# Linear heads' roots and inverses moved behind the key stream, output product split by readiness, page table loaded on GpSimd's queue

**Trace summary.** One profiled execution on the slowest core, in us unless ns is written; L12 is line 12 of the kernel. 1 busy time (PEld: TensorE's weight loads), 2 busy tenths in 40 slices (PEclk: granted clock), 3 DMA queues, 4 the chain that ended last, 5 costly groups with the idle time before them and its releaser, 6 DMA issues.

```text
span 3294.4 us, 45923 instructions
## 1 busy us (share of the span) xinstructions
PE 2987.7 (91%) x16542; PEld 2431.1 (74%) x16542; DVE 1525.0 (46%) x2818; ACT 671.9 (20%) x1265; POOL 172.9 (5%) x201
## 2 busy tenths in 40 slices
PE   4999999997787889999979999999878889899996
PEld 3888877887765468888768888788776556688885
DVE  4444445435556344445354453453455552544534
ACT  1111001223355311110011100122343541111000
POOL 2000000000032100000000000000002320000000
PEclk7999999999898899999989999999888989999998
DMA  6432121220057723222232222222103675232121
GB/s 153 114 85 80 56 85 52 76 68 13 29 180 218 218 77 90 77 74 60 71 102 79 78 59 83 61 76 64 55 0 122 195 215 164 65 88 78 54 78 63
DMA packets 365169, 301.07 MB, mean 91 GB/s; under 512 B 20946, under 2 KB 336556, under 8 KB 364850
## 3 DMA queue, kind: packets, MB, share of 16 engines
q1 hardware_dynamic: 340060, 213.88, 23.3%
q0 software_dynamic: 24960, 85.21, 8.2%
HBM read 287.20 MB, written 14.45 MB: 92 GB/s over the span
## 4 chain that ended last, share of the span: by engine, by line
PE 83%; DVE 6%; ACT 3%; issue 2%; DMA 2%; DVEq 2%; SPq 1%; ACTq 0%; POOL 0%; POOLq 0%
PE banks L686 30%; PE banks L742 17%; PE banks L798 13%; PE banks L709 5%; PE banks L1208 4%; PE banks L653 3%; PE banks L872 2%; PE banks L880 2%; PE banks L884 1%; DVE normed_or_mixed L1624 1%; PE banks L1039 1%; PE banks L1103 1%; DMA arena<-in_cache_v,layer_cache_rows 1%; PE banks L818 1%; DMA arena<-in_cache_win_v 1%
## 5 line engine op out<-in xcount | busy, mean ns | idle before, releaser
L798 PE MATMUL banks<-normed_or_mixed,weight_slots 128*128 128x272 f32 x1792 | 418.4, 396 | 10.5 <-DVE normed_or_mixed L1624 10.5
L798 PEld LDWEIGHTS banks<-normed_or_mixed,weight_slots 128*128 128x128 f32 x1792 | 343.7, 192 | 83.6 <-DVE normed_or_mixed L1624 12.1
L686 PE MATMUL banks<-arena 128*128 128x272 f32 x1408 | 345.2, 399 | 15.0 <-DVE arena L1649 15.0
L686 PE MATMUL banks<-normed_or_mixed,arena 128*128 128x272 f32 x1408 | 337.0, 392 | 0.0
L686 PEld LDWEIGHTS banks<-arena 128*128 128x128 f32 x1408 | 272.4, 194 | 75.1 <-DVE arena L1649 17.7
L686 PEld LDWEIGHTS banks<-normed_or_mixed,arena 128*128 128x128 f32 x1408 | 267.6, 190 | 55.1
L1266 ACT ACTIVATE hidden_or_projected<-banks 128x1024 f32<-128x1024 f32 (+4 forms) x160 | 137.1, 864 | 237.4 <-PE banks L653 158.4
L742 PE MATMUL banks<-hidden_or_projected,keys_values_by_token 128*128 128x272 f32 x704 | 177.0, 392 | 0.0
L742 PE MATMUL banks<-arena,keys_values_by_token 128*128 128x272 f32 x704 | 169.2, 392 | 0.0
L742 PE MATMUL banks<-hidden_or_projected,weight_slots 128*128 128x272 f32 x704 | 169.2, 392 | 0.0
L653 PE MATMUL banks<-constants,hidden_or_projected 128*128 128x128 f32 (+2 forms) x880 | 136.0, 307 | 27.7 <-DMA hidden_or_projected<-in_x_sample 11.6
(11 more groups left out here) (372 smaller groups left out, 4356.9 us busy)
## 6 DMA issues: line engine op xcount, KB each, us to landing
weight_slots<-in_w_down SPq DMA_DIRECT2D x128, 256.0 KB
weight_slots<-in_w_in SPq DMA_DIRECT2D x28, 1024.0 KB
keys_values_by_token<-in_w_gate SPq DMA_DIRECT2D x48, 512.0 KB, 5.1
keys_values_by_token<-in_w_up SPq DMA_DIRECT2D x48, 512.0 KB, 5.1
weight_slots<-in_w_gate SPq DMA_DIRECT2D x40, 512.0 KB, 5.0
weight_slots<-in_w_up SPq DMA_DIRECT2D x40, 512.0 KB, 5.1
hidden_or_projected<-in_cache_win_k SPq DMA_DIRECT2D x112, 128.0 KB, 5.0
weight_slots<-in_w_down SPq DMA_DIRECT2D x64, 192.0 KB
```

The source lines that it names most:

```text
L686: mm = pe.matmul(ps[:, bank, 0:HALF], weights[:, k, :], acts[:, k, :], start=first and k == 0, stop=k == 3, skip_group_check=True)
L798: mm = pe.matmul(half(bank + 2 * u, h), wslot[:, slot, at:at + 128], hT[:, k, h * HALF:(h + 1) * HALF], start=k == 0, stop=k == KD - 1)
```

**Old kernel.**

| what | value |
|---|---|
| median of 3 runs (lowest to highest) | 3297.02 us (3292.99 to 3300.78) |
| the profiled execution: its own time; its span | 3296.06 us; 3294.4 us |
| mean granted TensorE clock | 0.943 of full speed |
| busy: PE, DVE, ACT, POOL | 2987.7, 1525.0, 671.9, 172.9 us |
| chain that ended last: PE, DVE, ACT, DMA | 83%, 6%, 3%, 2% of the span |
| PE busy in 983 to 1042, 1042 to 1107, 1107 to 1143 us (key stream and its end, first layer) | 42.93 of 59, 53.68 of 65, 29.29 of 36 us |
| output product of the first layer (L1208), 256 matmuls on the chain from 1143.61 us | 59.94 us |
| product behind each inverse of the linear heads (L2055) | 0.73 us |

**Reference program.**

```python
for l in range(DEPTH):                                   # DEPTH = 2, D_MODEL = 1024
    xp = xp + half_ffn(xp, norm_ffn1[l], w1_gate[l], w1_up[l], w1_down[l]); xs = ...
    ...
    xp = xp + mix_p @ w_out[l]; xs = xs + mix_s @ w_out[l]
    xp = xp + half_ffn(xp, norm_ffn2[l], ...); xs = ...

# mix = concat[A | B | C], 512 + 256 + 256 columns
o_a, s = gated_delta_rule(q, k, v, g, beta, s0)                        # A, linear heads, 4 x 128
o_a = rms_norm(o_a, a_norm_w) * silu(a_z)
o_b = dilated attention over the window cache, 4 heads of 64           # B
k_past = pool_k[page_table]; v_past = pool_v[page_table]               # C, paged cache of 2048 keys
o_c = (softmax(q1 k) - lam * softmax(q2 k)) @ v
o_c = rms_norm(o_c, c_norm_w) * (1 - lam_init)
```

**Change tried.** The page table and `ba_weights` are loaded on GpSimd's queue, once the norm columns are out (`setup_ev` 6), and the row numbers are worked out in each layer ahead of the projection. The square root of the linear heads comes after the exponential of heads B, behind the stream; the inverses of tiles 0 and 1 come behind that, those of tiles 2 and 3 behind the heads C. The output product of the first two column blocks takes tiles 0, 1, 6, 7, then 2, 3, then 4, 5, and waits for each group by itself.

```diff
@@ sync @@
-            for l in range(DEPTH):
-                ld(all_ba[:, l], A["w_in"][l, :, BA_COL:BC_COL].rearrange("(k p) n -> p k n", p=128), "in_lam")
-            for pg in range(4):
-                src = bass.AP(tensor=A["page_table"].tensor, offset=pg, ap=[[0, 32], [4, 32]])
-                sp.dma_start(page_of[32 * pg:32 * pg + 32, 0, :], src, ...).then_inc(s["in_pages"], 16)
-                for g in range(2):
-                    src = bass.AP(tensor=A["page_table"].tensor, offset=64 * g + 16 * pg, ap=[[0, 32], [1, 16]])
-                    sp.dma_start(page_of[32 * pg:32 * pg + 32, 1, 16 * g:16 * g + 16], src, ...).then_inc(s["in_pages"], 16)
@@ gpsimd, before the bias tables @@
+            gp.wait_ge(s["setup_ev"], 6)
+            for l in range(DEPTH):
+                st(all_ba[:, l], A["w_in"][l, :, BA_COL:BC_COL].rearrange("(k p) n -> p k n", p=128), "in_pages")
+            for pg in range(4):
+                ...
+                gp.dma_start(page_of[32 * pg:32 * pg + 32, 0, :], src, ...).then_inc(s["in_pages"], 16)
+                for g in range(2):
+                    ...
+                    gp.dma_start(page_of[32 * pg:32 * pg + 32, 1, 16 * g:16 * g + 16], src, ...).then_inc(s["in_pages"], 16)
             gp.wait_ge(s["setup_ev"], 11)
@@ tensor, w_out @@
-                pe.wait_ge(s["gdone"], l * 14 + 16)
+                pe.wait_ge(s["gdone"], l * 14 + 14)
                 pe.wait_ge(s["w_loaded0"], (l * 33 + 19 + 1) * 32)
                 for o in range(2):
-                    part(o, (0, 1, 2, 3, 6, 7), False)
+                    part(o, (0, 1, 6, 7), False)
+                pe.wait_ge(s["gdone"], l * 14 + 16)
+                for o in range(2):
+                    part(o, (2, 3), False)
                 pe.wait_ge(s["pv_out"], l * 2 + 2)
                 for o in range(2):
                     part(o, (4, 5))
@@ scalar @@
-            act.wait_ge(s["in_lam"], 16 * 8)
+            act.wait_ge(s["in_lam"], 16 * 6)
...
-            def root_of(base, u, rnb, scale, bank=0):
+            def root_of(base, u, rnb, scale, bank=0, ahead=1):
...
-                act.wait_ge(s["gdone"], base + u + 1)
+                act.wait_ge(s["gdone"], base + u + ahead)
@@ scalar, attention @@
-                    if n == 21:
-                        act.drain()
-                        act.activation(rn4[:, :, :], rn4[:, :, :], ACT.Sqrt, bias=eps, scale=1.0 / DK).then_inc(s["d_root"], 1)
...
                 act.activation(b_s[:, :], b_s[:, :], ACT.Exp, bias=b_mx[:, 1:2], accum_out=b_mx[:, 2:3])\
                     .then_inc(s["b_exp"], 1)
+                act.activation(rn4[:, :, :], rn4[:, :, :], ACT.Sqrt, bias=eps, scale=1.0 / DK).then_inc(s["d_root"], 1)
...
-                    root_of(l * 14 + 12, u, rn4, 1.0 / 64, 6 - 6 * u)
+                    root_of(l * 14 + 12, u, rn4, 1.0 / 64, 6 - 6 * u, -u)
@@ vector, setup @@
-            dve.wait_ge(s["in_lam"], 16 * 8)
+            dve.wait_ge(s["in_lam"], 16 * 6)
...
-            dve.wait_ge(s["in_pages"], 16 * 12)
-            cp(row_f[:, :], page_of[:, :, :].rearrange("p a n -> p (a n)"))
             dve.drain()
-            dve.tensor_scalar(row_f[:, :], row_f[:, :], float(PAGE // 4), C("p32"), ALU.mult, ALU.add)
-            dve.drain()
-            for l in range(DEPTH):
-                dve.tensor_scalar(cache_rows[:, l, :], row_f[:, :], float(l * POOL_PAGES * PAGE // 4), None, ALU.add)
-            dve.drain()
@@ vector, attention @@
-                    if n in (23, 26, 30, 35):
-                        norm_a((23, 26, 30, 35).index(n))
...
                 dve.tensor_scalar(b_diag, C("ident"), b_mx[:, 3:4], None, ALU.mult).then_inc(s["b_max"], 1)
+                for i in range(2):
+                    norm_a(i)
                 dve.wait_ge(s["pv_mm"], l * 4 + 2)
                 heads_out(6, 2)
                 for u in range(2):
                     inverse_root(l * 14 + 12, u, rn4)
                     o = hT[:, 6 + u, :]
                     stt(o, o, cnorm, rn4[:, u, :], ALU.mult, ALU.mult).then_inc(s["gdone"], 1)
+                for i in range(2, 4):
+                    norm_a(i)
                 dve.wait_ge(s["pv_mm"], l * 4 + 4)
                 heads_out(4, 3)
@@ vector, layer loop @@
-                cp(lay_rows[:, :], cache_rows[:, ds(l, 1), :].rearrange("p l n -> p (l n)"))
...
-                cp(lay_ba[:, :, :], all_ba[:, ds(l, 1)].rearrange("p l k n -> p (l k) n"))
...
-                dve.tensor_tensor(sign, sign, C("m0"), ALU.add).then_inc(s["layer_vecs"], 1)
+                dve.tensor_tensor(sign, sign, C("m0"), ALU.add)
...
                 norm(l * 3 + 1, lay_norm[:, 8:16])
+                dve.wait_ge(s["in_pages"], 16 * 14)
+                alone(dve)
+                cp(lay_ba[:, :, :], all_ba[:, ds(l, 1)].rearrange("p l k n -> p (l k) n"))
+                cp(row_f, page_of[:, :, :].rearrange("p a n -> p (a n)"))
+                dve.drain()
+                dve.tensor_scalar(row_f, row_f, float(PAGE // 4), C("p32"), ALU.mult, ALU.add)
+                dve.drain()
+                dve.tensor_scalar(lay_rows[:, :], row_f, C("loff")[:, ds(l, 1)], None, ALU.add).then_inc(s["layer_vecs"], 1)
                 project(l)
```

More of the change, by code:

```diff
@@ L49, in columns @@
                     ("lm", 7 * 128), ("tri4", 32), ("neg4", 128), ("blk4", 32), ("bsel", 8), ("comb", 64),
-                    ("offc", 16), ("offb", 8), ("esum", 64), ("m0", 1), ("m1", 1), ("eps", 1), ("one", 1), ("lam0", 2), ("oml", 2), ("p32", 1)):
+                    ("offc", 16), ("offb", 8), ("esum", 64), ("m0", 1), ("m1", 1), ("eps", 1), ("one", 1), ("lam0", 2), ("oml", 2), ("p32", 1), ("loff", 2)):
         where[name] = (at, at + n)
@@ L99, in constant_arrays @@
     put("eps", np.full((128, 1), EPS))
+    put("loff", np.tile(np.arange(DEPTH) * float(POOL_PAGES * PAGE // 4), (128, 1)))
     put("one", np.ones((128, 1)))
@@ L169, in trunk @@
         page_of = sb("page_of_row", 2, 32, dt=I32)
-        cache_rows = sb("cache_rows", DEPTH, 64, dt=U32)
         lay_rows = sb("layer_cache_rows", 64, dt=U32)
@@ L229, in trunk @@
         lam_prod, r_end = carve(arena, r_end, 2, DEPTH * 32)
-        row_f, _ = carve(arena, 9600, 64)
+        row_f = bias_cn[:, :, :].rearrange("p g n -> p (g n)")
         y_rows, _ = carve(work, 0, 5, D)
@@ L437, in _ @@
             ld(dt_c, A["dt_bias"].rearrange("l h -> (l h)").partition_broadcast(128), "in_lam")
-            for l in range(DEPTH):
-                ld(all_ba[:, l], A["w_in"][l, :, BA_COL:BC_COL].rearrange("(k p) n -> p k n", p=128), "in_lam")
-            for pg in range(4):
-                src = bass.AP(tensor=A["page_table"].tensor, offset=pg, ap=[[0, 32], [4, 32]])
-                sp.dma_start(page_of[32 * pg:32 * pg + 32, 0, :], src, allow_slow_non_contiguous=True)\
-                    .then_inc(s["in_pages"], 16)
-                for g in range(2):
-                    src = bass.AP(tensor=A["page_table"].tensor, offset=64 * g + 16 * pg, ap=[[0, 32], [1, 16]])
-                    sp.dma_start(page_of[32 * pg:32 * pg + 32, 1, 16 * g:16 * g + 16], src,
-                                 allow_slow_non_contiguous=True).then_inc(s["in_pages"], 16)
             def load_pair(l, w, p, par, g):
@@ L563, in st @@
                 return gp.dma_start(dst, src).then_inc(s[name], 16)
+            gp.wait_ge(s["setup_ev"], 6)
+            for l in range(DEPTH):
+                st(all_ba[:, l], A["w_in"][l, :, BA_COL:BC_COL].rearrange("(k p) n -> p k n", p=128), "in_pages")
+            for pg in range(4):
+                src = bass.AP(tensor=A["page_table"].tensor, offset=pg, ap=[[0, 32], [4, 32]])
+                gp.dma_start(page_of[32 * pg:32 * pg + 32, 0, :], src, allow_slow_non_contiguous=True)\
+                    .then_inc(s["in_pages"], 16)
+                for g in range(2):
+                    src = bass.AP(tensor=A["page_table"].tensor, offset=64 * g + 16 * pg, ap=[[0, 32], [1, 16]])
+                    gp.dma_start(page_of[32 * pg:32 * pg + 32, 1, 16 * g:16 * g + 16], src,
+                                 allow_slow_non_contiguous=True).then_inc(s["in_pages"], 16)
             gp.wait_ge(s["setup_ev"], 11)
```

**Outcome.** The edit saved 1.3% of the run time.

| what | value |
|---|---|
| median of 4 runs (lowest to highest) | 3256.68 us (3252.66 to 3263.44) |
| kernel before, beside it | 3298.9 us |
| ratio to before | 0.9872, 95% interval 0.9842 to 0.9902: 42.2 us faster |
| the profiled execution: its own time; its span | 3260.61 us; 3258.9 us |
| mean granted TensorE clock | 0.947 |

The change makes the kernel faster by 1.3%. The two profiled executions differ by 35.5 us, less than the medians: the one of before ran 2.8 us under its median, the one of after 3.9 us over its own.

What follows compares the result with a forecast made beforehand. It took the kernel as bound by TensorE. The start's 14 us plus 2 x (9.5 - 4.7) for attention gave about 24 us, less something for slower value loads: 22 us, so 3275 us, range 3263 to 3288.

Steps and rivals of the forecast that it cites:

- The start: Kernel start: without the page table ahead, the first weights arrive at 33 to 36 us, saving 12 to 16, say 14 us.
- The tiny packets: Start, slower case: page and ba loads' packets hold the first weights back until after 50 us; slower had chance 0.06.
- The end of the attention: Before the output product: 16 ready matmuls last 3.7 us, then TensorE waits for two inverses, 4.7 us lost a layer.
- the key stream: Attention's key stream: TensorE's waits for softmax weights shrink once root and inverses leave, 9 to 10 us a layer back.
- the square root with its table loads: Key stream: root and table loads lie fully on the path, about 4.7 us.
- four inverses: Key stream: they mostly hide in TensorE's time between two logits, counted at 1.2 us each.
- slower value loads: Loads that already bound one step: an unspecified deduction, taking the net from about 24 to 22 us.

**Why the prediction was wrong.**

**The start was right.** The forecast gave 14 us for taking the page table out of the way of the first weights. The first product began 14.0 us earlier, and with that part alone the kernel took 3279.4 us, 17.2 us less than before (by its interval 10 to 23). The tiny packets, feared to hold the first weights back, did not: the weight mix on VectorE began at 34.63 us, inside the 33 to 36 of the forecast, straight behind VectorE's own work.

**The end of the attention is the step that failed.** The forecast said: TensorE has 16 matmuls ready while two inverses are outstanding, 3.7 us at 0.234 us each, and then waits 4.7 us a layer. The 0.234 us came from 59.94 us over 256 entries of the chain; but the output product is 8 column blocks by 8 tiles by 2 halves, 128 products a layer, so each float32 product is two records of the trace. Sixteen products last 32 x 0.234 = 7.5 us, and the inverses that they have to cover end 1123.07 - 1115.66 = 7.4 us after they begin. The trace shows no gap in either layer, and the first layer's output product lasts 59.57 us for 59.94. The Trainium skill, "FP8 and Floating Point Precision", "TensorE Precision Notes", says that a true float32 product takes four passes through the array; worked out at 2.4 GHz that is an estimate of 4 x 272 / 2.4 GHz = 0.45 us for one of these, and the trace, with 2 x 0.233 = 0.47, agrees. When the split of the output product was taken back alone, the kernel took 3273.5 us, 16.8 more than with it, and TensorE stood still for 6.3 and 7.2 us in the two layers. The term, 9.4 us for both layers, measured zero. The cover is a close one: when the attention was changed and the page table left where it was, the 32 records lasted 7.59 us in the first layer and TensorE then waited 0.85 us. In the changed kernel's first layer the clock was partly down at this point (0.75 from 1115 to 1120 us), which stretched the records.

With that term at zero, the forecast's own terms give 14 + 19 - 2 = 31 us, about 3266. The traces give 35.5 us: the 2 us did not show, and the key stream gave 22.3 for 19. The medians give 42.2.

**The key stream was about right in its sum and wrong in its parts, so that its sum was partly luck.** The forecast gave 9.5 us a layer: 4.7 for the square root with its table loads, wholly on the path, and 1.2 for each of four inverses. The traces give 13.8 us from the first product to the output product in the first layer and 8.5 from there to the second's. TensorE's wait for the softmax weights fell from 16.0 to 9.1 us in the first layer and from 15.8 to 8.5 in the second. With the root alone put back into the stream it was 14.2 and 13.2 us. So the root is worth 5.1 and 4.7 us of that wait, about the 4.7 forecast. The rest of it, 1.8 and 2.6 us, is left for the four inverses; another wait of TensorE, for a ScalarE copy, shrank by 1.3 us in each layer (5.4 to 4.1) and stayed short with the root back. Together that is 3.1 and 3.9 us, less than the 4.8 forecast for the inverses, and it is worked out as a remainder: no run put the inverses back alone.

The forecast had no term for TensorE's clock, which made up for it in the first layer: between the two softmax maxima of heads C, where the root had stood, the same 652 matmul records were busy for 57.71 us instead of 60.64.

How much a wait cost by the clock varied. With the root put back, the stretch between the maxima went from 70.4 to 80.5 us in the first layer (81.1 before the change): behind a wait of 5.30 us the granted clock was at 0.50 instead of 1.00, that is 1.2 instead of 2.4 GHz, for 9.6 us, and the records took 5.4 us longer. In the second layer the same wait was followed by some 3 us at half clock, the stretch went from 75.0 to 79.3 us (84.0 before), and the records took no longer. In the kernel before, too, the waits of 5.30 us in the two layers were followed by only 2.5 to 3.3 us at half clock. The 16.8 us that the root cost when put back are therefore not what its removal gained. A copy of 2.02 us in the root's place, with no table load, made that wait 2.51 us for 0.41, brought the clock down for about 9.5 us in both layers, and cost 12.9 us in all. The Trainium skill, "TensorE: Matmul & The Clock Gate", Part 1, says that the throttled clock is the default and that activity releases it; the half clock behind each of these waits agrees.

**The 2 us taken off for slower value loads** did not show: TensorE waited 4.3 us for cached values in the first layer's stream before and 4.7 after, 4.7 and 4.4 in the second's.

**The main cause** of the measured 42 us is two parts of about equal weight, which the runs show one by one: the start, 17.2 us when done alone, and the attention, 21.1 us when done alone, with at most 0.85 us a layer lost at its end. What stays open is the remaining 4 us, which is about the spread of the medians. The profiled executions add up the other way, 20.6 and 25.4 us for the parts and 35.5 for both. Open, too, is why the second layer's stretch, with the same code, took 73.0 us in one kernel and 75.0 in another, and why the half clock behind the same wait lasted 2.5 to 3.5 us five times and 9.6 us once.

**What to carry to other kernels.**

Count products and records before multiplying: the time of one record came from the trace, the number of products from the source, and a factor of two lay between them. Price a wait of TensorE by what follows it as well: in a stretch of short matmuls, 2.1 us of added wait made the stretch 7.0 and 6.3 us longer in the two layers, while 4.9 us of it cost 10.1 and 4.3. Work on another engine that stands between TensorE and its next input was here better moved whole than shortened: the square root in the stream cost 16.8 us, a copy that left less than half of its wait still 12.9. And where late results feed a long product, order its terms by readiness: two inverses of 3.55 us with their products were covered by the terms already there, all but 0.85 us at most.

**What the runs showed of the hardware that was not expected.**

A wait of 2.51 us, behind stretches at full clock, was followed by the half clock (0.50 from 985 to 990 us) and the turns of one key chunk took 1.91 us for 1.04; a wait of 0.41 us in the same place left the clock at 1.00. The length of the wait did not set how long the half clock lasted behind it: in three traces, six waits of 5.30 us were followed by 2.5 to 3.5 us of it five times and by 9.6 us once, two waits of 2.51 us by about 9.5 us. With the loads of the page table and the beta and decay columns on GpSimd's queue, the trace counts 14738 packets under 512 bytes for 20946 before, and the twelve pieces were issued between 24.79 and 31.9 us, while on SyncE's queue they took from 18.60 to 34.4.
